# Where the weights lie against the moving rows, modulo 256 bytes, in an encoder kernel on one Trainium2 core

## The chip, the core and the metric

The kernel runs on one core of one Trainium2 chip. The metric is the device time of one execution in microseconds. TensorE multiplies and writes to PSUM, VectorE (DVE), ScalarE (ACT) and GpSimd (POOL) do the elementwise work, SyncE (SP) issues the loads. On TensorE a matmul needs its 128 x 128 weights loaded first; the profile shows the loads as a row of their own (PEld), beside the matmuls (PE).

## What is computed

Two layers of an encoder over two batches of 256 tokens, all in f32. Cut to what matters here:

```python
for l in range(DEPTH):                                   # 2 layers
    h = x + 0.5 * swiglu(rmsnorm(x), wg1, wu1, wd1)      # 1024 -> 2816 -> 1024
    p = rmsnorm(h) @ w_in                                # 1024 -> 3584
    ret = retention(...); dif = diff_attn(...)           # 4 + 4 heads
    h = h + concat([ret, dif]) @ w_out
    h = h + 0.5 * swiglu(rmsnorm(h), wg2, wu2, wd2)
    x = rmsnorm(h)
def swiglu(x, wg, wu, wd): return (silu(x @ wg) * (x @ wu)) @ wd
```

Nearly all of TensorE's work is these products of activations with weights.

## The kernel before

Activations lie transposed: 128 features on the partitions, the 512 tokens of both batches along the row. An f32 operand is split into two parts of the type that TensorE takes at full rate, `hi` (rounded, by ACT) and `lo` (the rest, by POOL or DVE). One product of a 128 x 128 weight tile with moving rows is then three matmuls, hi by hi, hi by lo and lo by hi: the function `three` (lines 771, 772, 773), and the same spread over other lines in `first_two`, `first_units` and `fresh_product`.

Two kinds of work use the weights:

- **Plain units**: all 512 tokens move past 8 (or 6) weight tiles. The two "classic" feature tiles at the head of each feed-forward part, the input and output projections and the down products of the last chunk are of this kind. At the very end some of the down products run on one batch, 256 columns at a time (`half_down`).
- **Block products**: the rest of the feed-forward part is done by a fast 2 x 2 block multiplication with seven products in place of eight. A block has seven products (`p1` to `p7`, through `fast_product`), each of 4 weight tiles by 256 moving columns by 3 matmuls, so 84 matmuls. There are 28 blocks in a feed-forward part, two parts in a layer and two layers: 112 blocks, 9408 matmuls of 256 columns. Their moving rows are the normed activations (`hg_hi`, `hg_lo`), mixtures of them (`mix_hi`, `mix_lo`), the gated activations (`a_hi`, `a_lo`) and mixtures of these (`s14_h`, `s14_l`, `s2_h`, `s2_l`; the profile writes `s_h`, `s_l`).

The weights sit in six slots of 8 tiles. Slots 0 to 3 are `w_hi` and `w_lo`, slots 4 and 5 `w_hi_x` and `w_lo_x`; `w_tiles(s, n, at_)` gives the tiles of a slot. Blocks with an even number use slots 0, 1, 2, those with an odd number 3, 4, 5. Plain units use all of them in turns. A weight tile is 512 bytes of a partition's row, a moving row of 256 tokens is 1024 bytes, so all tiles of a slot have the same address modulo 256, and so have all rows of a moving buffer. The order on every engine is written out by hand in program order; semaphores tie the engines together slot by slot. Waiting before a product is, for instance, `pe.wait_ge(g_lo, ...)` (weights' low part done by POOL) and `pe.wait_ge(x_lo, ...)` (that of a sum of weights, by DVE).

Buffers are laid out in the order in which they are declared. This gives, as address modulo 256 in the built program of before:

| buffer | modulo 256 |
|---|---|
| `hg_hi`, `hg_lo`, `a_hi`, `a_lo` | 128 |
| `w_hi`, `w_lo` (slots 0 to 3) | 128 |
| `w_hi_x`, `w_lo_x` (slots 4, 5) | 96 |
| `mix_hi`, `mix_lo`, `s14`, `s2` | 96 |

The offset of weights from moving rows, taken as weights minus moving modulo 256, is therefore 0 for `hg` and `a` by slots 0 to 3 and for the mixtures by slots 4 and 5, 32 for mixtures by slots 0 to 3, and 224 for `hg` and `a` by slots 4 and 5.

Of the kernel before, what the change touches and what calls it, by code (L numbers as in the profile page):

```python
# [30 lines left out]
F32R = mybir.dt.float32r  # L31
# [29 lines left out]
FAST = NF - CLASSIC  # L61
KH = KD // 2


# [135 lines left out]
def build(nc, x, w_gu, w_dn, w_p, w_o, par, lam_vec, table, one_hot, cossin, rel, ident_in, centre_in, y):  # L200
    with ExitStack() as ctx:
# [31 lines left out]
        blocks_r = sb("blocks_r", [P, P], F32R)  # L233
        pr = sb("pr", [P, N_PAR])
        eps = sb("eps", [P, 1])
# [403 lines left out]
        def _(pool):  # L639
# [26 lines left out]
            def lo_gate(l, f, b):  # L666

                m = index(f, b)
                pool.wait_ge(g_hi, at(g_hi, l, m + 1))
                hi, lo_ = w_tiles(FAST_SLOTS[b % 2][0])  # L670
                pool.tensor_tensor(columns(lo_), raw_tiles(RAW_AT["t", m, 0], UT), columns(hi).bitcast(F32),  # L671
                                   ALU.subtract).then_inc(g_lo, 1)
# [12 lines left out]
            def lo_differences(l, f, b):  # L685
                pool.wait_ge(t13_hi, at(t13_hi, l, index(f, b) + 1))
                hi, lo_ = w_tiles(FAST_SLOTS[b % 2][1])
                both = raw_of(b)[:, :].rearrange("p (a b) -> p a b", a=2)[:, :, 0:KH * P]
                pool.tensor_tensor(columns(lo_).rearrange("p (a b) -> p a b", a=2), both,  # L689
                                   columns(hi).rearrange("p (a b) -> p a b", a=2).bitcast(F32),  # L690
                                   ALU.subtract).then_inc(t13_lo, 1)

            def lo_b22(l, f, b):
                pool.wait_ge(b22_hi, at(b22_hi, l, index(f, b) + 1))
                hi, lo_ = w_tiles(FAST_SLOTS[b % 2][2], KH, KH)
                pool.tensor_tensor(columns(lo_), raw_block(b, 1, 1), columns(hi).bitcast(F32),
                                   ALU.subtract).then_inc(b22_lo, 1)
# [69 lines left out]
        def _(pe):  # L767
            def three(out, w, m_hi, m_lo, first, last):

                hi, lo_ = w_tiles(w[0], 1, w[1])  # L770
# [14 lines left out]
            def fresh_product(l, out, u, s, m_hi, m_lo):  # L785

                pe.wait_ge(hi_done, at(hi_done, l, u + 1))
                for k in range(UT):
                    pe.matmul(out, w_hi[:, s, k, :], m_hi[:, k, :], start=k == 0, stop=False)
                    pe.matmul(out, w_hi[:, s, k, :], m_lo[:, k, :], start=False, stop=False)  # L790
                pe.wait_ge(lo_done, at(lo_done, l, u + 1))
                for k in range(UT):
                    last = pe.matmul(out, w_lo[:, s, k, :], m_hi[:, k, :], start=False, stop=k == UT - 1)
                return last

            def first_two(l, outs, u, n0, done, between=None):
# [7 lines left out]
                for s in range(2):  # L804
                    pe.wait_ge(hi_done, at(hi_done, l, u + s + 1))
                    for k in range(EARLY):
                        if s == 0:
                            tile_hi(k)
                        pe.matmul(outs[s], w_hi[:, s, k, :], hg_hi[:, k, :], start=k == 0, stop=False)  # L809
                for s in range(2):  # L810
                    pe.wait_ge(lo_done, at(lo_done, l, u + s + 1))
                    for k in range(EARLY):
                        pe.matmul(outs[s], w_lo[:, s, k, :], hg_hi[:, k, :], start=False, stop=False)  # L813
                for s in range(2):
                    for k in range(EARLY):
                        if s == 0:
                            tile(k)
                        pe.matmul(outs[s], w_hi[:, s, k, :], hg_lo[:, k, :], start=False, stop=False)  # L818
                for s in range(2):
# [8 lines left out]
            def first_units():  # L828
# [3 lines left out]
                def high(s, k):  # L832
                    if s == 0:
                        pe.wait_ge(hg_hi_done, at(hg_hi_done, 0, k + 1))
                    pe.matmul(outs[s], w_hi[:, s, k, :], hg_hi[:, k, :], start=k == 0, stop=False)

                def moving_low(s, k):
                    if s == 0:
                        pe.wait_ge(hg_ready, at(hg_ready, 0, k + 1))
                    pe.matmul(outs[s], w_hi[:, s, k, :], hg_lo[:, k, :], start=False, stop=False)  # L840

                def weight_low(s, k, last=False):
                    return pe.matmul(outs[s], w_lo[:, s, k, :], hg_hi[:, k, :], start=False, stop=last)

# [20 lines left out]
                pe.wait_ge(hg_ready, at(hg_ready, 0, KD))  # L865
                pe.matmul(outs[0], w_hi[:, 0, KD - 1, :], hg_lo[:, KD - 1, :], start=False, stop=True).then_inc(gu_done, 1)
                moving_low(1, KD - 1)
# [375 lines left out]
        def _(act):  # L1243
# [27 lines left out]
            def hi_gate(l, f, b):  # L1271
                m = index(f, b)
                raw_wait(l, ("t", m, 0))
                slot_free(l, f, b, 0, 4 if after_first_pair(b) else 2)
                act.activation(columns(w_tiles(FAST_SLOTS[b % 2][0])[0]), raw_tiles(RAW_AT["t", m, 0], UT),  # L1275
                               ACT.Copy).then_inc(g_hi, 1)

            def hi_differences(l, f, b):
                act.wait_ge(t13_done, at(t13_done, l, index(f, b) + 1))
                slot_free(l, f, b, 1, 5 if after_first_pair(b) else 7)  # L1280
                both = raw_of(b)[:, :].rearrange("p (a b) -> p a b", a=2)[:, :, 0:KH * P]
                hi = columns(w_tiles(FAST_SLOTS[b % 2][1])[0]).rearrange("p (a b) -> p a b", a=2)
                act.activation(hi, both, ACT.Copy).then_inc(t13_hi, 1)  # L1283

            def hi_b22(l, f, b):
                raw_wait(l, ("t", index(f, b), 1))
                slot_free(l, f, b, 2, 3)
                hi, _ = w_tiles(FAST_SLOTS[b % 2][2], KH, KH)
                act.activation(columns(hi), raw_block(b, 1, 1), ACT.Copy).then_inc(b22_hi, 1)
# [12 lines left out]
            def hi_t2(l, f, b):  # L1302
                act.wait_ge(t2_done, at(t2_done, l, index(f, b) + 1))
                slot_free(l, f, b, 2, 6 if after_first_pair(b) else 4)
                act.activation(columns(w_tiles(FAST_SLOTS[b % 2][2], KH)[0]), t_sum, ACT.Copy).then_inc(x_hi, 1)

            def hi_t4(l, f, b):
# [3 lines left out]
                act.wait_ge(p_done[q], at(p_done[q], l, m + 1))  # L1311
                act.activation(columns(w_tiles(t4_slot(b), KH)[0]), t_sum, ACT.Copy).then_inc(x_hi, 1)

# [434 lines left out]
        def _(dve):  # L1748
# [111 lines left out]
            def lo_t(l, f, b, which):  # L1860
                dve.wait_ge(x_hi, at(x_hi, l, 2 * index(f, b) + which + 1))
                hi, lo_ = w_tiles(t4_slot(b) if which else FAST_SLOTS[b % 2][2], KH)
                dve.tensor_tensor(columns(lo_), t_sum, columns(hi).bitcast(F32), ALU.subtract).then_inc(x_lo, 1)
# [598 lines left out]
```

## Time and profile before

| | us |
|---|---|
| median of 3 runs | 1855.51 (1855.32 to 1855.52) |
| the profiled execution | 1855.92 |
| its span, first to last instruction | 1854.1 |
| TensorE busy with matmuls | 1840.2 |
| loads of weights on TensorE | 1709.8 |
| DVE, POOL, ACT busy | 1374.6, 1348.4, 1018.1 |

Matmuls are pipelined and their recorded ends are modelled. So the number to read is not the length of a matmul's record but the distance from its start to the start of the next: over a stretch without waits, the time from the first start to the first start behind it, divided by the matmuls in it. In the timeline starts stand to 0.01 us, so a product of 12 matmuls gives its mean to about a nanosecond.

### The profile page before, as it was taken

To read this page: it belongs to the slowest core of one execution; us is meant where nothing else is said; L and a number is where in the kernel's file an instruction comes from. 1 tells how busy PE (TensorE), PEld (TensorE's weight loads), DVE (VectorE), ACT (ScalarE), POOL (GpSimd) and SP (SyncE) were. 2 spreads that over 40 slices of the span, in tenths; PEclk is the share of its full clock that TensorE was granted. 3 is DMA by queue.
4 is the path that set the end of the run, shared out by engine and by line. 5 is a ranking of instruction groups with operands and counts; after the bars stand their busy time and mean duration, and the time that the engine had idled before them with its cause. 6 is when DMAs were issued, how large, how long until landed. Compare 5 with 4: busy or idle time off the path is not lost. (4 is left out here: it accounts for less than half of the span.)

```text
span 1854.1 us, 33605 instructions
## 1 busy us (share of the span) xinstructions
PE 1840.2 (99%) x12744; PEld 1709.8 (92%) x12744; DVE 1374.6 (74%) x2409; ACT 1018.1 (55%) x1770; POOL 1348.4 (73%) x880
## 2 busy tenths in 40 slices
PE   9999999999999999999999999999999999999998
PEld 7999999887888999999889999998778889999997
DVE  7878886656755887887688888767477478878774
ACT  7656545456435655555575465545564266555553
POOL 6988897555445898988479998855544368989873
PEclk9999999999999999999999999999999999999999
DMA  4433333232223233323234233223222133233232
GB/s 149 152 108 122 108 117 113 80 103 69 69 69 114 78 106 114 104 103 109 75 114 138 96 110 115 95 89 114 80 69 69 57 114 108 98 115 106 100 112 72
DMA packets 56461, 186.73 MB, mean 101 GB/s; under 512 B 6600, under 2 KB 10440, under 8 KB 56300
## 3 DMA queue, kind: packets, MB, share of 16 engines
q1 hardware_dynamic: 54000, 181.09, 29.3%
q10 hardware_dynamic: 2300, 3.48, 0.5%
q8 instruction: 102, 1.67, 0.4%
q14 instruction: 59, 0.48, 0.1%
HBM read 182.44 MB, written 3.15 MB: 100 GB/s over the span
## 5 line engine op out<-in xcount | busy, mean ns | idle before, releaser
L771 PE MATMUL bank<-hg_hi,w_hi 128*128 128x256 f32 (+1 forms) x1396 | 445.6, 319 | 0.0
L772 PE MATMUL bank<-hg_lo,w_hi 128*128 128x256 f32 (+1 forms) x1396 | 441.9, 317 | 0.0
L773 PE MATMUL bank<-hg_hi,w_lo 128*128 128x256 f32 (+1 forms) x1396 | 441.6, 316 | 0.0
L662 POOL TENSOR_TENSOR w_lo<-raw,w_hi 128x512 fp32r<-128x512 f32 (+1 forms) x194 | 259.6, 1361 | 218.5 <-ACT w_hi L1258 218.5
L771 PEld LDWEIGHTS bank<-hg_hi,w_hi 128*128 128x128 f32 x1396 | 265.2, 190 | 19.8 <-issue 2.7
L773 PEld LDWEIGHTS bank<-hg_hi,w_lo 128*128 128x128 f32 x1396 | 265.5, 190 | 17.5
L772 PEld LDWEIGHTS bank<-hg_lo,w_hi 128*128 128x128 f32 x1396 | 265.5, 190 | 16.8
L1338 ACT ACTIVATE bank<-bank 128x512 f32<-128x512 f32 x88 | 51.1, 581 | 251.6 <-DVE bank L1920 251.6
L1258 ACT ACTIVATE w_hi<-raw 128x1024 fp32r<-128x1024 f32 (+1 forms) x97 | 98.8, 1023 | 120.2 <-PE bank L773 95.7
L689 POOL TENSOR_TENSOR w_lo<-raw_x,w_hi 128x1024 fp32r<-128x1024 f32 x56 | 134.9, 2409 | 26.2 <-ACT w_hi L1283 26.2
L671 POOL TENSOR_TENSOR w_lo<-raw_x,w_hi 128x1024 fp32r<-128x1024 f32 x56 | 136.2, 2432 | 16.9 <-ACT w_hi L1275 16.9
L689 POOL TENSOR_TENSOR w_lo_x<-raw,w_hi_x 128x1024 fp32r<-128x1024 f32 x56 | 135.0, 2410 | 14.0 <-ACT w_hi_x L1283 14.0
L771 PE MATMUL bank<-a_hi,w_hi 128*128 128x256 f32 (+1 forms) x472 | 141.0, 299 | 0.0
L772 PE MATMUL bank<-a_lo,w_hi 128*128 128x256 f32 (+1 forms) x472 | 140.5, 298 | 0.0
L773 PE MATMUL bank<-a_hi,w_lo 128*128 128x256 f32 (+1 forms) x472 | 140.4, 298 | 0.0
L771 PE MATMUL bank<-mix_hi,w_hi_x 128*128 128x256 f32 x480 | 135.6, 283 | 1.6 <-DVE u L1889 1.6
L671 POOL TENSOR_TENSOR w_lo<-raw,w_hi 128x1024 fp32r<-128x1024 f32 x56 | 136.5, 2437 | 0.0
L771 PE MATMUL bank<-mix_hi,w_hi 128*128 128x256 f32 x480 | 135.4, 282 | 0.8 <-POOL w_lo L689 0.5
L773 PE MATMUL bank<-mix_hi,w_lo_x 128*128 128x256 f32 x480 | 135.5, 282 | 0.0
L772 PE MATMUL bank<-mix_lo,w_hi 128*128 128x256 f32 x480 | 135.2, 282 | 0.0
L772 PE MATMUL bank<-mix_lo,w_hi_x 128*128 128x256 f32 x480 | 135.1, 281 | 0.0
L773 PE MATMUL bank<-mix_hi,w_lo 128*128 128x256 f32 x480 | 134.6, 280 | 0.0
(345 smaller groups left out, 5839.5 us busy)
## 6 DMA issues: line engine op xcount, KB each, us to landing
raw<-in_w_gu SPq DMA_DIRECT2D x96, 512.0 KB, 3.9
raw_x<-in_w_gu SPq DMA_DIRECT2D x80, 512.0 KB, 4.4
raw<-in_w_p SPq DMA_DIRECT2D x56, 512.0 KB, 3.3
raw_x<-in_w_dn SPq DMA_DIRECT2D x32, 512.0 KB, 4.4
raw<-in_w_dn SPq DMA_DIRECT2D x32, 512.0 KB, 4.3
raw<-in_w_o SPq DMA_DIRECT2D x16, 512.0 KB, 3.3
raw_x<-in_w_dn SPq DMA_DIRECT2D x16, 384.0 KB, 3.9
raw<-in_w_dn SPq DMA_DIRECT2D x16, 384.0 KB, 3.4
```

The lines of the kernel that those rows point to most:

```text
L662: ins = pool.tensor_tensor(columns(lo_[:, part, :]), source[:, part.start * P:part.stop * P], columns(hi[:, part, :]).bitcast(F32), ALU.su ...
L671: pool.tensor_tensor(columns(lo_), raw_tiles(RAW_AT["t", m, 0], UT), columns(hi).bitcast(F32), ALU.subtract).then_inc(g_lo, 1)
L689: pool.tensor_tensor(columns(lo_).rearrange("p (a b) -> p a b", a=2), both, columns(hi).rearrange("p (a b) -> p a b", a=2).bitcast(F32), A ...
L771: pe.matmul(out, hi[:, 0, :], m_hi, start=first, stop=False)
L772: pe.matmul(out, hi[:, 0, :], m_lo, start=False, stop=False)
L773: return pe.matmul(out, lo_[:, 0, :], m_hi, start=False, stop=last)
L1258: act.activation(columns(hi), raw_tiles(RAW_AT["e", e], TILES_OF[e]), ACT.Copy).then_inc(hi_done, 1)
L1338: act.activation(gated, gated, ACT.Silu).then_inc(silu_done, 1)
```

## The change

The four weight buffers become two, `w` for slots 0 to 3 and `w_x` for slots 4 and 5, each with its hi part and then its lo part. `w_tiles` gets a shift: plain units use it with 16 elements (64 bytes), block products go through the new `block_tiles` with none. Small buffers are moved or added (`pr` ahead of `w`, a filler `before_w`, a filler `gap`, a spacer of 64 elements between slots 2 and 3 and at the end of a part), so that the addresses come out as meant.

```diff
+PLAIN_AT = 16
+SPACER = 64
+W_AT = (0, UT * P, 2 * UT * P, 3 * UT * P + SPACER)
+W_PART = SLOTS * UT * P + SPACER
+X_PART = 2 * UT * P
+GAP = 48
...
-        w_hi = sb("w_hi", [P, SLOTS, UT, P], F32R)
-        w_lo = sb("w_lo", [P, SLOTS, UT, P], F32R)
+        pr = sb("pr", [P, N_PAR])
+        sb("before_w", [P, 56])
+        w = sb("w", [P, 2 * W_PART + PLAIN_AT], F32R)
...
+        sb("gap", [P, GAP])
...
-            w_hi_x = sb_ffn("w_hi_x", [P, 2, UT, P], F32R)
-            w_lo_x = sb_ffn("w_lo_x", [P, 2, UT, P], F32R)
+            w_x = sb_ffn("w_x", [P, 2 * X_PART + PLAIN_AT], F32R)
...
-        def w_tiles(s, n=UT, at_=0):
-
-            hi, lo = (w_hi[:, s], w_lo[:, s]) if s < SLOTS else (w_hi_x[:, s - SLOTS], w_lo_x[:, s - SLOTS])
-            return hi[:, at_:at_ + n, :], lo[:, at_:at_ + n, :]
+        def w_tiles(s, n=UT, at_=0, shift=PLAIN_AT):
+
+            buffer, part, first = (w, W_PART, W_AT[s]) if s < SLOTS else (w_x, X_PART, (s - SLOTS) * UT * P)
+            first += shift + at_ * P
+            hi, lo = buffer[:, first:first + n * P], buffer[:, part + first:part + first + n * P]
+            return hi.rearrange("p (a b) -> p a b", b=P), lo.rearrange("p (a b) -> p a b", b=P)
+
+        def block_tiles(s, n=UT, at_=0):
+
+            return w_tiles(s, n, at_, 0)
...
             def fast_product(q, w, half, m_hi, m_lo, ks=range(KH), out=None):
 
                 for k in ks:
-                    last = three(prod[q] if out is None else out, (w, KH * half + k), m_hi[:, k, :], m_lo[:, k, :], k == 0, k == KH - 1)
+                    last = three(prod[q] if out is None else out, (w, KH * half + k), m_hi[:, k, :], m_lo[:, k, :],
+                                 k == 0, k == KH - 1, block_tiles)
```

The ACT, POOL and DVE functions that fill the slots take the same tiles. In the built program of after all moving buffers of the products (`hg`, `a`, `mix`, `s14`, `s2`) stand at 128 modulo 256, block weights at 64 in all six slots, plain weights at 128 in all six. The offset is thus 192 for every block product and 0 for every plain unit. Apart from names and source lines the instructions of every engine, their shapes, their order and their waits are those of before. Some attention buffers (`v`, `dkq`, `rkq`, `s1` to `s4`) go from 96 to 64.

## Rows read from the trace of the kernel before

**Rows 1.** The page: busy us (share) xinstructions by engine, and the granted clock.
```profile
span 1854.1 us, 33605 instructions
PE 1840.2 (99%) x12744; PEld 1709.8 (92%) x12744; DVE 1374.6 (74%) x2409; ACT 1018.1 (55%) x1770; POOL 1348.4 (73%) x880
PEclk9999999999999999999999999999999999999999
```

**Rows 2.** Waits of TensorE: engine line waited for: total us, times, longest us.
```profile
PE bank L771 <- DVE u L1889: 2.4, 3, 1.2
PE bank L835 <- ACT hg_hi L1721: 1.5, 1, 1.5
PE bank L778 <- POOL ones L640: 1.0, 1, 1.0
```

**Rows 3.** Timeline, second run of 28 blocks: first start, and the start behind it.
```profile
614.94 0.28 PE L771 MATMUL bank<-hg_hi,w_hi 128*128 128x256 f32 x1
...
894.73 0.40 PE L771 MATMUL pair<-a_hi,w_hi 128*128 128x512 f32 x1
```

**Rows 4.** Timeline, product p3 of an even block: first matmul, and the next product's.
```profile
85.77 0.28 PE L771 MATMUL bank<-hg_hi,w_hi 128*128 128x256 f32 x1
...
87.21 0.28 PE L771 MATMUL bank<-hg_hi,w_hi 128*128 128x256 f32 x1
```

**Rows 5.** Timeline, p3 of the odd block behind it, its weights in slot 5.
```profile
95.77 0.28 PE L771 MATMUL bank<-hg_hi,w_hi_x 128*128 128x256 f32 x1
...
96.60 0.28 PE L772 MATMUL bank<-hg_lo,w_hi_x 128*128 128x256 f32 x1
96.71 0.28 PE L773 MATMUL bank<-hg_hi,w_lo_x 128*128 128x256 f32 x1
96.83 0.28 PE L771 MATMUL bank<-hg_hi,w_hi_x 128*128 128x256 f32 x1
...
97.18 0.29 PE L771 MATMUL bank<-a_hi,w_hi 128*128 128x256 f32 x1
```

**Rows 6.** Timeline, p6 of an even block, mixtures by slot 2.
```profile
78.64 0.28 PE L771 MATMUL bank<-mix_hi,w_hi 128*128 128x256 f32 x1
...
80.06 0.28 PE L771 MATMUL bank<-hg_hi,w_hi 128*128 128x256 f32 x1
```

**Rows 7.** Timeline, two plain down units of 18 matmuls, then the projection.
```profile
919.94 0.39 PE L771 MATMUL pair<-a_hi,w_hi 128*128 128x512 f32 x1
...
924.03 0.40 PE L771 MATMUL pair<-a_hi,w_hi_x 128*128 128x512 f32 x1
...
928.23 1.09 PE L809 MATMUL bank<-hg_hi,w_hi 128*128 128x512 f32 x4
```

**Rows 8.** TensorE groups by form: line names shapes xcount | busy us, mean ns.
```profile
L772 PE MATMUL bank<-hg_lo,w_hi 128*128 128x256 f32 x960 | 271.7, 283 | 0.0
L772 PE MATMUL bank<-hg_lo,w_hi_x 128*128 128x256 f32 x320 | 89.2, 279 | 0.0
L772 PE MATMUL pair<-a_lo,w_hi 128*128 128x512 f32 x114 | 44.5, 390 | 0.0
L772 PE MATMUL pair<-a_lo,w_hi_x 128*128 128x512 f32 x54 | 21.4, 395 | 0.0
L772 PE MATMUL pair<-hg_lo,w_hi_x 128*128 128x512 f32 x32 | 12.7, 395 | 0.0
```

**Rows 9.** Timeline, neighbouring single matmuls of block products.
```profile
59.84 0.28 PE L772 MATMUL bank<-mix_lo,w_hi 128*128 128x256 f32 x1
59.97 0.28 PE L773 MATMUL bank<-mix_hi,w_lo 128*128 128x256 f32 x1
60.08 0.28 PE L771 MATMUL bank<-hg_hi,w_hi 128*128 128x256 f32 x1
```

**Rows 10.** Groups on POOL by form, those of one block with slots 0 to 2.
```profile
L671 POOL TENSOR_TENSOR w_lo<-raw_x,w_hi 128x1024 fp32r<-128x1024 f32 x56 | 136.2, 2432 | 16.9 <-ACT w_hi L1275 16.9
L689 POOL TENSOR_TENSOR w_lo<-raw_x,w_hi 128x1024 fp32r<-128x1024 f32 x56 | 134.9, 2409 | 26.2 <-ACT w_hi L1283 26.2
L681 POOL TENSOR_TENSOR raw_x<-raw_x 128x512 f32<-128x512 f32 x56 | 72.8, 1300 | 8.3 <-POOL w_lo L671 0.4
L683 POOL TENSOR_TENSOR raw_x<-raw_x 128x512 f32<-128x512 f32 x56 | 72.6, 1297 | 4.4
L696 POOL TENSOR_TENSOR w_lo<-raw_x,w_hi 128x512 fp32r<-128x512 f32 x56 | 72.7, 1298 | 13.1 <-ACT w_hi L1289 13.1
```

More of the change, by code:

```diff
@@ L233, in build @@
         blocks_r = sb("blocks_r", [P, P], F32R)
-        pr = sb("pr", [P, N_PAR])
         eps = sb("eps", [P, 1])
@@ L485, in t4_slot, with w_tile, w_low_tile @@
             return FAST_SLOTS[b % 2][0 if first_pair(b) else 2]
-        def w_tiles(s, n=UT, at_=0):
-            hi, lo = (w_hi[:, s], w_lo[:, s]) if s < SLOTS else (w_hi_x[:, s - SLOTS], w_lo_x[:, s - SLOTS])
-            return hi[:, at_:at_ + n, :], lo[:, at_:at_ + n, :]
+        def w_tiles(s, n=UT, at_=0, shift=PLAIN_AT):
[5 more added lines that the diff above has]
+            return w_tiles(s, n, at_, 0)
+        def w_tile(s, k):
+            return w_tiles(s, 1, k)[0][:, 0, :]
+        def w_low_tile(s, k):
+            return w_tiles(s, 1, k)[1][:, 0, :]
         def half_tokens(half):
@@ L669, in lo_gate @@
                 pool.wait_ge(g_hi, at(g_hi, l, m + 1))
-                hi, lo_ = w_tiles(FAST_SLOTS[b % 2][0])
+                hi, lo_ = block_tiles(FAST_SLOTS[b % 2][0])
                 pool.tensor_tensor(columns(lo_), raw_tiles(RAW_AT["t", m, 0], UT), columns(hi).bitcast(F32),
@@ L686, in lo_differences @@
                 pool.wait_ge(t13_hi, at(t13_hi, l, index(f, b) + 1))
-                hi, lo_ = w_tiles(FAST_SLOTS[b % 2][1])
+                hi, lo_ = block_tiles(FAST_SLOTS[b % 2][1])
                 both = raw_of(b)[:, :].rearrange("p (a b) -> p a b", a=2)[:, :, 0:KH * P]
@@ L694, in lo_b22 @@
                 pool.wait_ge(b22_hi, at(b22_hi, l, index(f, b) + 1))
-                hi, lo_ = w_tiles(FAST_SLOTS[b % 2][2], KH, KH)
+                hi, lo_ = block_tiles(FAST_SLOTS[b % 2][2], KH, KH)
                 pool.tensor_tensor(columns(lo_), raw_block(b, 1, 1), columns(hi).bitcast(F32),
@@ L767, in _, with three @@
         def _(pe):
-            def three(out, w, m_hi, m_lo, first, last):
-                hi, lo_ = w_tiles(w[0], 1, w[1])
+            def three(out, at_, m_hi, m_lo, first, last, tiles=w_tiles):
+                hi, lo_ = tiles(at_[0], 1, at_[1])
                 pe.matmul(out, hi[:, 0, :], m_hi, start=first, stop=False)
@@ L788, in fresh_product @@
                 for k in range(UT):
-                    pe.matmul(out, w_hi[:, s, k, :], m_hi[:, k, :], start=k == 0, stop=False)
-                    pe.matmul(out, w_hi[:, s, k, :], m_lo[:, k, :], start=False, stop=False)
+                    pe.matmul(out, w_tile(s, k), m_hi[:, k, :], start=k == 0, stop=False)
+                    pe.matmul(out, w_tile(s, k), m_lo[:, k, :], start=False, stop=False)
                 pe.wait_ge(lo_done, at(lo_done, l, u + 1))
                 for k in range(UT):
-                    last = pe.matmul(out, w_lo[:, s, k, :], m_hi[:, k, :], start=False, stop=k == UT - 1)
+                    last = pe.matmul(out, w_low_tile(s, k), m_hi[:, k, :], start=False, stop=k == UT - 1)
                 return last
@@ L808, in first_two @@
                             tile_hi(k)
-                        pe.matmul(outs[s], w_hi[:, s, k, :], hg_hi[:, k, :], start=k == 0, stop=False)
+                        pe.matmul(outs[s], w_tile(s, k), hg_hi[:, k, :], start=k == 0, stop=False)
                 for s in range(2):
@@ L812, in first_two @@
                     for k in range(EARLY):
-                        pe.matmul(outs[s], w_lo[:, s, k, :], hg_hi[:, k, :], start=False, stop=False)
+                        pe.matmul(outs[s], w_low_tile(s, k), hg_hi[:, k, :], start=False, stop=False)
                 for s in range(2):
@@ L817, in first_two @@
                             tile(k)
-                        pe.matmul(outs[s], w_hi[:, s, k, :], hg_lo[:, k, :], start=False, stop=False)
+                        pe.matmul(outs[s], w_tile(s, k), hg_lo[:, k, :], start=False, stop=False)
                 for s in range(2):
@@ L834, in high @@
                         pe.wait_ge(hg_hi_done, at(hg_hi_done, 0, k + 1))
-                    pe.matmul(outs[s], w_hi[:, s, k, :], hg_hi[:, k, :], start=k == 0, stop=False)
+                    pe.matmul(outs[s], w_tile(s, k), hg_hi[:, k, :], start=k == 0, stop=False)
                 def moving_low(s, k):
@@ L839, in moving_low @@
                         pe.wait_ge(hg_ready, at(hg_ready, 0, k + 1))
-                    pe.matmul(outs[s], w_hi[:, s, k, :], hg_lo[:, k, :], start=False, stop=False)
+                    pe.matmul(outs[s], w_tile(s, k), hg_lo[:, k, :], start=False, stop=False)
                 def weight_low(s, k, last=False):
-                    return pe.matmul(outs[s], w_lo[:, s, k, :], hg_hi[:, k, :], start=False, stop=last)
+                    return pe.matmul(outs[s], w_low_tile(s, k), hg_hi[:, k, :], start=False, stop=last)
                 pe.wait_ge(hi_done, at(hi_done, 0, 1))
@@ L865, in first_units @@
                 pe.wait_ge(hg_ready, at(hg_ready, 0, KD))
-                pe.matmul(outs[0], w_hi[:, 0, KD - 1, :], hg_lo[:, KD - 1, :], start=False, stop=True).then_inc(gu_done, 1)
+                pe.matmul(outs[0], w_tile(0, KD - 1), hg_lo[:, KD - 1, :], start=False, stop=True).then_inc(gu_done, 1)
                 moving_low(1, KD - 1)
@@ L1274, in hi_gate @@
                 slot_free(l, f, b, 0, 4 if after_first_pair(b) else 2)
-                act.activation(columns(w_tiles(FAST_SLOTS[b % 2][0])[0]), raw_tiles(RAW_AT["t", m, 0], UT),
+                act.activation(columns(block_tiles(FAST_SLOTS[b % 2][0])[0]), raw_tiles(RAW_AT["t", m, 0], UT),
                                ACT.Copy).then_inc(g_hi, 1)
@@ L1281, in hi_differences @@
                 both = raw_of(b)[:, :].rearrange("p (a b) -> p a b", a=2)[:, :, 0:KH * P]
-                hi = columns(w_tiles(FAST_SLOTS[b % 2][1])[0]).rearrange("p (a b) -> p a b", a=2)
+                hi = columns(block_tiles(FAST_SLOTS[b % 2][1])[0]).rearrange("p (a b) -> p a b", a=2)
                 act.activation(hi, both, ACT.Copy).then_inc(t13_hi, 1)
@@ L1287, in hi_b22 @@
                 slot_free(l, f, b, 2, 3)
-                hi, _ = w_tiles(FAST_SLOTS[b % 2][2], KH, KH)
+                hi, _ = block_tiles(FAST_SLOTS[b % 2][2], KH, KH)
                 act.activation(columns(hi), raw_block(b, 1, 1), ACT.Copy).then_inc(b22_hi, 1)
@@ L1304, in hi_t2 @@
                 slot_free(l, f, b, 2, 6 if after_first_pair(b) else 4)
-                act.activation(columns(w_tiles(FAST_SLOTS[b % 2][2], KH)[0]), t_sum, ACT.Copy).then_inc(x_hi, 1)
+                act.activation(columns(block_tiles(FAST_SLOTS[b % 2][2], KH)[0]), t_sum, ACT.Copy).then_inc(x_hi, 1)
             def hi_t4(l, f, b):
@@ L1311, in hi_t4 @@
                 act.wait_ge(p_done[q], at(p_done[q], l, m + 1))
-                act.activation(columns(w_tiles(t4_slot(b), KH)[0]), t_sum, ACT.Copy).then_inc(x_hi, 1)
+                act.activation(columns(block_tiles(t4_slot(b), KH)[0]), t_sum, ACT.Copy).then_inc(x_hi, 1)
             def copy_p1(l, f, b):
@@ L1861, in lo_t @@
                 dve.wait_ge(x_hi, at(x_hi, l, 2 * index(f, b) + which + 1))
-                hi, lo_ = w_tiles(t4_slot(b) if which else FAST_SLOTS[b % 2][2], KH)
+                hi, lo_ = block_tiles(t4_slot(b) if which else FAST_SLOTS[b % 2][2], KH)
                 dve.tensor_tensor(columns(lo_), t_sum, columns(hi).bitcast(F32), ALU.subtract).then_inc(x_lo, 1)
```

## The prediction

> **What bounds the kernel now.** I read the page's busy shares first, then TensorE's waits, then the timeline of single products. TensorE is busy for 1840.2 of 1854.1 us at full granted clock, and no other engine is above 74% [rows 1]. Its longest total of waits for one releaser is 2.4 us, the next 1.5 and 1.0 [rows 2]. So the time is a sum of distances between matmul starts, and a change that only moves addresses can act through these distances or hardly at all.
>
> The reader is to see that these distances are not all alike for matmuls of one shape. A product of 12 matmuls by 256 columns takes 1.44 us where weights and moving rows stand in one class (offset 0): 120.0 ns each [rows 4]. The same moving rows by weights at offset 224, that is 32 bytes below, take 1.41 us, 117.5 ns each [rows 5]. Mixtures by weights 32 bytes above take 1.42 us, 118.3 ns each [rows 6]. For 512 columns it is the other way round: the unit at offset 0 takes 4.09 us for 18 matmuls, 227.2 ns each, and its neighbour at offset 224 takes 4.20, 233.3 ns each [rows 7]. The groups over the whole run say the same in the length of the records, 283 against 279 ns for 256 columns and 390 against 395 for 512 [rows 8]. While one matmul streams, the next weights are loaded, so the offset decides how the two reads meet, and it costs or saves some ns a matmul.
>
> The Trainium skill speaks against this in TensorE: Matmul & The Clock Gate, Part 2 (step 1 of "Step-by-step: what each phase is for"): TensorE has two independent read ports, and "Loading the next tile's weights doesn't steal SBUF read bandwidth from the running matmul." By that rule the address of the weights would change nothing. The two neighbouring units disagree by 6.1 ns a matmul [rows 7], so I give it a small chance only, below.
>
> **The change part by part.** There are no new instructions, waits or transfers, and no order changes. Queues and semaphores are as before, so nothing is moved past anything. Three things change.
>
> Plain units in slots 4 and 5 go from offset 224 to 0. These are 512-column matmuls by `w_hi_x` and `w_lo_x`: 54 in each of the three parts with `a` and 32 in each with `hg` (54 and 32 by the counts) [rows 8], so 3 x 86 = 258. Both prices stand in the trace: 258 x (233.3 - 227.2) = 1.6 us saved [rows 7]. Nothing hides it, since TensorE does not wait there. The last half products in these slots (72 matmuls by 256 columns) go from 224 to 0 too and could lose up to 2.5 ns each [rows 4, 5], 0.2 us; I leave that out.
>
> Block products go from a mix of 0, 32 and 224 to 192 throughout. Their present mean: a run of 28 blocks, 2352 matmuls, goes from 614.94 to 894.73, 118.96 ns each [rows 3]. There are 9408, so each nanosecond is 9.4 us. No row shows an offset of 192 (64 below), so the price is bounded by the nearest rows. From below: the best offset seen, 224, gives 117.5 over a product, but inside it single distances of 0.11 us stand beside 0.12 [rows 5], and 0.11 occurs elsewhere too [rows 9]. If the pattern settled at its best distance it would be some 112 (an estimate, since a start is given to 0.01 us). From above: single distances of 0.13 occur [rows 9], and at 512 columns the step of 32 bytes cost 6.1 ns [rows 7], which on top of 120.0 gives 126.1. Between these I go by the direction in the nearest rows of the same shape: 32 bytes below gives 2.5 ns less than 0 [rows 4, 5], 32 above gives 1.7 less [rows 4, 6]. Offset 0 is the worst of the three, on both sides, so I take one more step of 32 downwards at about the same gain: 117.5 - 2.5 = 115.0. I take 115.5, since the first matmuls of a product have to settle. The saving is 9408 x (118.96 - 115.5) = 32.6 us.
>
> The same page gives a single price that no row here has: by § Back-to-back issue gap a warm matmul of 256 columns alone would start every 256/2.4 + 2.5 = 109 ns, an estimate by the page. At that floor the saving would be 9408 x (118.96 - 109) = 94 us; the sum does not use it.
>
> Attention: the buffers that change class there are read by matmuls whose operands keep the same class among themselves, or by few instructions; I cost it at nothing, with 0.5 us either way.
>
> What comes next on the path when TensorE runs faster? A block now lasts 84 x 118.96 = 9.99 us; at 115.5 it lasts 9.70. POOL needs 2.43 + 2.41 + 1.30 + 1.30 + 1.30 = 8.74 us for a block [rows 10], so it keeps up until 104 ns a matmul, apart from its smaller pieces. DVE at 74% and ACT at 55% [rows 1] have room too. Yet the waits that exist, 2.4 us for DVE's `u` [rows 2], will lengthen a little when products come closer; I give back 1 us.
>
> Sum against the profiled execution: 1855.9 - 1.6 - 32.6 + 1.0 = 1822.7. The median is 0.4 lower than that execution, so 1822.3; I say 1822.5 us.
>
> **The rivals.** They differ in what offset 192 gives, since all else is the same.
>
> *The gain ends at 32 bytes.* Two reads that no longer start in one place may gain nothing more from being further apart. Then blocks get the 117.5 of offset 224 throughout: 9408 x (118.96 - 117.5) = 13.7, with the plain 1.6 gives 1840. For it: above and below 0 the gain is much alike (1.7 and 2.5), as if any offset would do. Against it: inside the product at 224 the distances still vary [rows 5], so the meeting is not gone.
>
> *A deeper gain.* All matmuls settle at about 112: 9408 x 6.96 = 65.5 us and 1.6, so 1788. For it: single distances of 0.11 exist at several offsets. Against it: no product in the rows holds them.
>
> *Nothing changes for blocks.* This holds if the distances come from the order of reads rather than from the class, or if the moved `mix` and `s` rows take away with one hand what the weights give. Then only the plain units gain: 1855.5 - 1.6 = 1854. The rule of two independent ports, above, would come out here, at 1855.5.
>
> *Slower: the stream meets the loads once more.* At 512 columns the offset of 224 makes a load cost 6.1 ns more than offset 0 does [rows 7], with the same buffers and tiles, so going away from 0 is not a gain by itself; what matters is where, during a load, the faster stream passes it. At 192 this can fall so that each load, or one in three, is met once more. In each: 126.1 ns, 9408 x 7.1 = 67 us lost, 1921. In one of three, as the three kinds of matmul have different distances at 224 [rows 5]: 120.0 + 2.0 = 122.0, 28.6 lost, 1.6 gained, 1882. It decides from a block mean of 119.1, where the plain gain is used up. Against it: at 256 columns both sides of 0 are better than 0. For it: only two steps of 32 are known, and they disagree between the two widths.
>
> **How the numbers follow.** Forecast (113 to 117 ns) 0.40; the gain ends at 32 bytes 0.22; deeper gain 0.08; nothing for blocks 0.10; slower 0.20. Faster by over 0.2% (3.7 us, about what a measurement of this kernel can tell from no change) is 0.40 + 0.22 + 0.08 = 0.70, within it 0.10, slower 0.20. The forecast's own range is 1800 to 1837. The range for 8 in 10 takes in the forecast, the gain that ends at 32 and no change (0.72), the deeper gain down to 1788 and the mild end of the slower case; it goes from 1786 to 1866 and leaves out some 0.03 below and 0.15 above.
>
> **What would show it.** In the profile after, right: a product of 12 block matmuls takes about 1.39 us, all alike whatever its buffers, a block 9.7 us in place of 10.0; the records by 256 columns fall from 283 to about 279 ns; down units by slots 4 and 5 take 4.09 us like their neighbours, their records 390. The waits of TensorE stay under some 8 us in all. Wrong: products by 256 columns at 1.41 us (the gain ends), 1.43 (nothing) or 1.45 and more (slower), or a spread among products with one offset, which would mean that the class alone does not set the distance. If the distances fall but the span does not follow, waits for DVE's `u` or `w_lo` in front of a product have to show it.

## The result, and the profile after

| | us |
|---|---|
| before, median | 1855.51 (1855.32 to 1855.86) |
| after, median of 4 runs | 1843.78 (1842.84, 1834.49, 1844.77, 1844.71) |
| ratio, with its 95% interval | 0.9926 (0.9912 to 0.994) |
| profiled execution of after, its span | 1842.84, 1841.0 |

The kernel became faster by 11.7 us. That is inside the range and in the forecast direction, but about a third of the 33 us that were forecast, and close to the rival that ends its gain at 32 bytes (1840). The four runs of after lie 10 us apart, while those of before lay within 0.6. This spread is taken up below.

The page of after, busy us (share) xinstructions by engine and the granted clock, answers to [rows 1]:

```profile
span 1841.0 us, 33605 instructions
PE 1826.0 (99%) x12744; PEld 1695.7 (92%) x12744; DVE 1376.1 (75%) x2409; ACT 1017.6 (55%) x1770; POOL 1351.7 (73%) x880
PEclk9999999999999999999999999999999999999999
```

The counts are those of before. TensorE's busy time fell by 14.2 us, the span by 13.1, and no other engine's moved by more than 3.3. The clock is granted in full, as before, so it has no part in the difference.

TensorE's waits in after (engine, line waited for: total us, times, longest us) answer to [rows 2]:

```profile
PE bank L789 <- DVE u L1908: 2.8, 3, 1.2
PE bank L853 <- ACT hg_hi L1740: 1.9, 1, 1.9
PE bank L796 <- POOL ones L658: 1.0, 1, 1.0
```

They are the same three, 0.8 us longer in sum. This view shows only idle times of TensorE of more than 0.15 us. Shorter waits show in the timeline alone, as a longer distance between two starts, and the next view holds one that is new. As in before, the span is a sum of distances between matmul starts.

The timeline of after (start us, record us, engine, line, operation). The first line is work of DVE. The next three are the last matmul ahead of a wait for it and the first two behind it. Then follow one block product of 12 matmuls, the start of the second run of 28 blocks, another product, the end of that run, and twice 18 matmuls of plain down units, the first by slots 4 and 5. They answer to [rows 3 to 7]:

```profile
226.03 0.41 DVE L1908 TENSOR_TENSOR u<-pair,p_copy 128x256 f32<-128x256 f32 x1
226.40 0.28 PE L791 MATMUL bank<-a_hi,w 128*128 128x256 f32 x1
226.59 0.36 PE L789 MATMUL bank<-s_h,w_x 128*128 128x256 f32 x1
226.78 0.28 PE L790 MATMUL bank<-s_l,w_x 128*128 128x256 f32 x1
...
270.19 0.28 PE L789 MATMUL bank<-hg_hi,w_x 128*128 128x256 f32 x1
...
271.55 0.28 PE L789 MATMUL bank<-hg_hi,w_x 128*128 128x256 f32 x1
...
608.44 0.28 PE L789 MATMUL bank<-hg_hi,w 128*128 128x256 f32 x1
...
700.80 0.28 PE L789 MATMUL bank<-a_hi,w 128*128 128x256 f32 x1
...
702.21 0.28 PE L789 MATMUL bank<-s_h,w_x 128*128 128x256 f32 x1
...
886.10 0.40 PE L789 MATMUL pair<-a_hi,w 128*128 128x512 f32 x1
...
904.96 0.39 PE L789 MATMUL pair<-a_hi,w_x 128*128 128x512 f32 x1
...
909.04 0.39 PE L789 MATMUL pair<-a_hi,w_x 128*128 128x512 f32 x1
...
911.08 0.39 PE L789 MATMUL pair<-a_hi,w 128*128 128x512 f32 x1
...
915.16 0.39 PE L789 MATMUL pair<-a_hi,w_x 128*128 128x512 f32 x1
```

There are two distances, not one. The product from 700.80 to 702.21 takes 1.41 us, 117.5 ns a matmul to the 0.01 us of the starts; averaged over many products of its kind it is 117.8. The product from 270.19 to 271.55 takes 1.36 us, 113.3 ns. Both are products at offset 192. Which buffers are read makes no difference any more. What differs is the stretch between two waits in which the product stands: inside a stretch every product has the same distance, and it changes only where TensorE has waited. At 226.40 to 226.78 such a place is seen, with 0.19 us twice in place of 0.12: DVE's `u` ends at 226.44, and the product that needs it starts 0.15 us later. Ahead of it products take 117.8 ns, and behind it 61 products, to the end of the run at 310.99, take 113.3. This is the only stretch of the profiled execution with the short distance.

At the same three matmuls of the same run, before shows little of this wait:

```profile
228.34 0.28 PE L773 MATMUL bank<-a_hi,w_lo 128*128 128x256 f32 x1
228.46 0.31 PE L771 MATMUL bank<-s_h,w_hi_x 128*128 128x256 f32 x1
228.61 0.28 PE L772 MATMUL bank<-s_l,w_hi_x 128*128 128x256 f32 x1
```

There the distances are 0.12 and 0.15 us. In after this place has 0.19 to 0.20 us twice in all four runs of 28 blocks, and in e1 below, whose products take 120.0 ns, it has 0.12 in all four. So it is the faster products that make TensorE arrive ahead of DVE here.

The second run of 28 blocks goes from 608.44 to 886.10, 277.66 us or 118.05 ns each, against 118.96 [rows 3]. The four runs in both profiles, by the same two starts each:

| run of 28 blocks | before us | after us | less |
|---|---|---|---|
| 1 | 282.88 | 277.53 | 5.35 |
| 2 | 279.79 | 277.66 | 2.13 |
| 3 | 282.09 | 280.63 | 1.46 |
| 4 | 279.77 | 277.66 | 2.11 |
| sum | 1124.53 | 1113.48 | 11.05 |
| rest of the span | 729.57 | 727.52 | 2.05 |

Some 3.3 us of run 1 are its one stretch at 113.3 (61 x 12 matmuls by 4.5 ns). The rest of the span holds the plain units: both sets of 18 now take 4.08 us, 226.7 ns a matmul, where [rows 7] had 4.09 and 4.20.

The groups of the hi by lo line by form in after (busy us, mean ns of one) answer to [rows 8]:

```profile
L790 PE MATMUL bank<-hg_lo,w 128*128 128x256 f32 x960 | 267.9, 279 | 0.0
L790 PE MATMUL bank<-hg_lo,w_x 128*128 128x256 f32 x320 | 89.3, 279 | 0.0
L790 PE MATMUL pair<-a_lo,w 128*128 128x512 f32 x114 | 44.4, 389 | 0.0
L790 PE MATMUL pair<-a_lo,w_x 128*128 128x512 f32 x54 | 21.0, 389 | 0.0
L790 PE MATMUL pair<-hg_lo,w_x 128*128 128x512 f32 x32 | 12.4, 389 | 0.0
```

The records fell as the prediction asked for: from 283 to 279 ns at 256 columns, from 395 to 389 at 512 by slots 4 and 5. At 256 columns that sign came true although the forecast distance did not, so it could not tell the two apart. And a group's mean hides that there are two kinds of products: between 700 and 740 us the records are 279 and 280 ns long, between 260 and 300 us all of them 276, and the group shows 279.

### The profile page after: what moved, and what is told of

Same layout as the page of the kernel before. It is cut to its first block and busy times, and to the rows that moved or that the text cites. A ratio compares the mean times of both kernels' runs of the same rounds, so it can differ in the third digit from the quotient of the medians.

```text
span 1841.0 us, 33605 instructions
## 1 busy us (share of the span) xinstructions
PE 1826.0 (99%) x12744; PEld 1695.7 (92%) x12744; DVE 1376.1 (75%) x2409; ACT 1017.6 (55%) x1770; POOL 1351.7 (73%) x880
## 5 line engine op out<-in xcount | busy, mean ns | idle before, releaser
L789 PE MATMUL bank<-hg_hi,w 128*128 128x256 f32 (+1 forms) x1396 | 442.2, 317 | 0.0
L790 PE MATMUL bank<-hg_lo,w 128*128 128x256 f32 (+1 forms) x1396 | 437.8, 314 | 0.0
L791 PE MATMUL bank<-hg_hi,w 128*128 128x256 f32 (+1 forms) x1396 | 437.8, 314 | 0.0
L680 POOL TENSOR_TENSOR w<-raw,w 128x512 fp32r<-128x512 f32 (+1 forms) x194 | 258.9, 1357 | 218.2 <-ACT w L1277 218.1
L789 PEld LDWEIGHTS bank<-hg_hi,w 128*128 128x128 f32 x1396 | 262.0, 188 | 19.9 <-issue 2.7
L791 PEld LDWEIGHTS bank<-hg_hi,w 128*128 128x128 f32 x1396 | 262.0, 188 | 17.6
L790 PEld LDWEIGHTS bank<-hg_lo,w 128*128 128x128 f32 x1396 | 261.8, 188 | 16.8
L707 POOL TENSOR_TENSOR w<-raw_x,w 128x1024 fp32r<-128x1024 f32 x56 | 135.2, 2415 | 26.4 <-ACT w L1302 26.4
L689 POOL TENSOR_TENSOR w<-raw_x,w 128x1024 fp32r<-128x1024 f32 x56 | 136.5, 2438 | 16.2 <-ACT w L1294 15.4
L707 POOL TENSOR_TENSOR w_x<-raw,w_x 128x1024 fp32r<-128x1024 f32 x56 | 136.2, 2431 | 14.2 <-ACT w_x L1302 14.2
L789 PE MATMUL bank<-a_hi,w 128*128 128x256 f32 (+1 forms) x472 | 139.9, 296 | 0.2 <-DVE a_lo L1866 0.2
L790 PE MATMUL bank<-a_lo,w 128*128 128x256 f32 (+1 forms) x472 | 138.9, 294 | 0.0
L791 PE MATMUL bank<-a_hi,w 128*128 128x256 f32 (+1 forms) x472 | 138.9, 294 | 0.0
L789 PE MATMUL bank<-mix_hi,w_x 128*128 128x256 f32 x480 | 134.4, 280 | 1.9 <-DVE u L1908 1.9
L789 PE MATMUL bank<-mix_hi,w 128*128 128x256 f32 x480 | 134.3, 280 | 1.0 <-POOL w L707 0.5
L791 PE MATMUL bank<-mix_hi,w 128*128 128x256 f32 x480 | 133.9, 279 | 0.0
L791 PE MATMUL bank<-mix_hi,w_x 128*128 128x256 f32 x480 | 133.9, 279 | 0.0
```

What stands on the lines that cost most here:

```text
L680: ins = pool.tensor_tensor(columns(lo_[:, part, :]), source[:, part.start * P:part.stop * P], columns(hi[:, part, :]).bitcast(F32), ALU.su ...
```

## The experiments

Three theories. Theory 1: the offset of the weights from the moving rows, modulo 256 bytes, sets the distance. Theory 2: what after gains comes from all moving rows standing in one class, whatever the weights' offset. Theory 3, formed from after's two distances: an offset allows a few steady distances, and the restart behind a wait picks one that holds until the next wait; 3a and 3b are forms of it that the expectation of e9 sets out.

Each experiment is after with its constants changed. The moving rows and all buffers behind the weights stay where they are. Except in e5, plain units keep offset 0 and only the block products' weights move against the rows; e9 adds a wait. Each time stands beside one of before from the same batch, and e1 to e10 are one execution each. Before itself moved from 1855.3 to 1858.3, in the last batch alone from 1855.45 to 1858.32, so single executions that differ by less than some 3 us are not told apart. At an offset with two distances one execution can be further off: those of after lie 10 us apart, those of offset 64 (e11) 14.

### Offset 0 (e1)

```diff
-PLAIN_AT = 16
+PLAIN_AT = 0
-GAP = 48
+GAP = 64
-        sb("before_w", [P, 56])
+        sb("before_w", [P, 72])
```

> The changed kernel with the block weights at offset 0 in place of 192; plain weights stay at 0, moving rows at 128. Theory 1 (the offset of weights from moving rows sets the distance between matmul starts): blocks settle at the 120.0 ns of offset 0 seen before, 9408 x (120.0 - 118.96) = 10 us more than before, less 1.6 for the plain units: about 1864 us. Theory 2 (the gain came from bringing all moving rows into one class, whatever the weights' offset): blocks keep the 117.8 ns of the changed kernel, about 1844 us.

Measured: 1863.97 us, before 1855.44. The timeline of e1, a product and the second run of 28 blocks:

```profile
617.05 0.28 PE L789 MATMUL bank<-hg_hi,w 128*128 128x256 f32 x1
...
700.58 0.28 PE L789 MATMUL bank<-a_hi,w 128*128 128x256 f32 x1
...
702.02 0.28 PE L789 MATMUL bank<-s_h,w 128*128 128x256 f32 x1
...
899.30 0.40 PE L789 MATMUL pair<-a_hi,w 128*128 128x512 f32 x1
```

The product takes 1.44 us, 120.0 ns, and so does nearly every product away from a wait; the whole run is 282.25 us, 120.01 ns. With the moving rows placed as in after and only the weights' offset changed, the kernel is slower than before by 8.5 us. That is the 1864 of theory 1, and theory 2 falls.

### Offset 224, one step of 32 (e2)

```diff
-PLAIN_AT = 16
+PLAIN_AT = 8
-GAP = 48
+GAP = 56
-        sb("before_w", [P, 56])
+        sb("before_w", [P, 64])
```

> Block weights at offset 224 (32 bytes below the moving rows), plain at 0. Theory 1: the 117.5 ns that products at 224 had before, now in all blocks, about 1841 us, with distances that vary inside a product as they did there (0.11 beside 0.12 us). Theory 2: 117.8 ns and all alike, 1844 us.

Measured: 1837.27 us, before 1855.44. A product of e2 in its second run:

```profile
881.87 0.28 PE L789 MATMUL bank<-hg_hi,w_x 128*128 128x256 f32 x1
...
883.27 0.28 PE L789 MATMUL bank<-hg_hi,w_x 128*128 128x256 f32 x1
```

It takes 1.40 us, and the mean of such products is 116.7 ns; nearly all steady products of this execution have it. Neither theory had this distance: theory 1 expected 117.5 with distances that vary inside a product, theory 2 117.8. The step of 32 is at least as good as the step of 64 in after, outside after's one short stretch: the further 2.5 ns that the prediction added for the second step are not there. At 224 the rows of before gave 117.5 [rows 5], in products between others at offset 0 and 32.

### Offset 64, the same distance on the other side (e3)

```diff
-PLAIN_AT = 16
+PLAIN_AT = 48
-GAP = 48
+GAP = 16
-        sb("before_w", [P, 56])
+        sb("before_w", [P, 24])
```

> Block weights at offset 64, as far above the moving rows as 192 is below. Theory 1: another steady distance than at 192; 32 above gave 118.3 and 32 below 117.5, so 118 to 119 ns and 1845 to 1854 us if above is a little worse throughout. Theory 2: 117.8 ns, 1844 us.

Measured: 1831.32 us, before 1855.44. One product of run 2 and one of run 4 in the timeline of e3:

```profile
851.02 0.28 PE L789 MATMUL bank<-mix_hi,w_x 128*128 128x256 f32 x1
...
852.38 0.28 PE L789 MATMUL bank<-hg_hi,w 128*128 128x256 f32 x1
...
1700.21 0.28 PE L789 MATMUL bank<-a_hi,w 128*128 128x256 f32 x1
...
1701.63 0.28 PE L789 MATMUL bank<-s_h,w_x 128*128 128x256 f32 x1
```

They take 1.36 and 1.42 us. These are after's two distances, 113.3 and 117.8, at an offset that mirrors after's; only the share differs. Both theories missed: theory 1 had 118 to 119 ns and 1845 us or more, theory 2 117.8 and 1844. That an offset has one distance of its own is refuted with it. Count the restarts behind waits that lead into a steady stretch of three products or more: in e3 12 of 22 led to the short distance, and in after 1 of 18. Run 2 with mostly short stretches took 269.76 us (114.69 ns), run 4 with mostly long ones 277.61. So the 7.9 us between two runs of the same blocks in one execution go with the distances of their stretches.

### Offset 128 (e4)

```diff
-PLAIN_AT = 16
+PLAIN_AT = 32
-GAP = 48
+GAP = 32
-        sb("before_w", [P, 56])
+        sb("before_w", [P, 40])
```

> Block weights at offset 128, the farthest there is modulo 256. If the gain grows with the distance of the two reads (theory 1a), below 117 ns a matmul and below 1836 us; if the offset 192 is a best place of its own (theory 1b), 118 ns or more and 1846 us or more. Theory 2: 117.8 ns, 1844 us.

Measured: 1855.85 us, before 1855.44. Products take between 118.2 and 119.1 ns in most stretches, with a mean of 118.7, and stand at 120.0 in others, the last 183 products of run 1 among them. The distance farthest from 0 is no gain at all over the mix of before, so theory 1a falls. The numbers that 1b gave are met, but 192 is not a best place of its own, since 64 was faster (e3).

### Plain units at 192 as well (e5)

```diff
-        def w_tiles(s, n=UT, at_=0, shift=PLAIN_AT):
+        def w_tiles(s, n=UT, at_=0, shift=0):
```

> The changed kernel with the plain weights at offset 192 too (the part of the change that gives plain units an offset of their own is undone). Theory 1 (offset and width set the distance): plain 512-column matmuls, some 2600 of them, leave the 227 ns of offset 0; if 192 acts on them as 224 does (233.3), 2600 x 6.1 = 16 us more than the changed kernel, 1850 to 1860 us with blocks at 118. Rival (plain units are indifferent to steps of 64 bytes): 1834 to 1845 us as the changed kernel.

Measured: 1851.28 us, before 1858.19. 18 matmuls of plain units in e5:

```profile
904.70 0.39 PE L789 MATMUL pair<-a_hi,w 128*128 128x512 f32 x1
...
908.82 0.39 PE L789 MATMUL pair<-a_hi,w 128*128 128x512 f32 x1
```

They take 4.12 us, 228.9 ns, against 226.7 in after. The time lies in theory 1's range, but the cost was put too high: 192 does not act on 512 columns as 224 does. The block products are as in after's long stretches (117.8). The kernel gains 6.9 us on before where after gained 11.7. Of the difference some 5 us are the plain units, by the 2.2 ns and the 2196 matmuls of 512 columns on the three lines (732 on each). Another 3.3 are the stretch at 113.3, which this execution doesn't have. The half products at the end go the other way: 256 columns at 192 took 113.3 ns there up to a wait (84 matmuls from 1823.87 to 1833.39) and 117.8 behind it, against 120.0 in after. So the part of the change that keeps plain units at offset 0 is worth its lines, and the two widths want different offsets.

### Steps of 16 bytes (e6, e7, e8) and offset 96 (e10)

e6, e7 and e8 put the blocks' tiles four numbers further into their slots; here the one at 208, the other two with other constants as well. e10 changes constants alone, as e1 to e4 do.

```diff
+BLOCK_AT = 4
...
-            return w_tiles(s, n, at_, 0)
+            return w_tiles(s, n, at_, BLOCK_AT)
```

> Block weights at offset 208, between 192 (118 or 113.4 ns, whichever a stretch falls into) and 224 (116.5 ns, always). Theory 3 (at some offsets the two reads lock in one of two ways, and which one depends on the moment at which a stretch starts after a wait): one or two steady distances out of 113.4, 116.5 and 118, so 1808 to 1846 us, with changes of distance only where TensorE waited. Rival (the distance falls smoothly with the offset and the two values at 192 are disturbance from other engines): between 116.5 and 118 ns, 1837 to 1845 us, and changes of distance anywhere.

> Block weights at offset 176, on the other side of 192. Theory 3: steady stretches again, each with one distance from its first matmul behind a wait to the next wait; which one cannot be told beforehand, 1808 to 1856 us. Rival (smooth): between the 118 ns of 192 and the 118.8 of 128, 1844 to 1852 us.

> Block weights at offset 48, 16 bytes short of 64, which had more stretches at 113.4 ns than 192. Theory 3: steady stretches, one or two distances, 1808 to 1846 us. Rival (smooth, rising from 64 towards the 120 of offset 0): 118 to 119 ns throughout, 1844 to 1855 us.

> Block weights at offset 96, between 64 (113.4 or 118 ns) and 128 (119 to 120). Theory 3: one or two steady patterns; which cannot be told from the neighbours, 1808 to 1856 us. A smooth rise from 64 to 128 would give 116 to 119 ns, 1830 to 1852 us.

Measured: 208 gave 1846.73, 176 gave 1848.37 and 48 gave 1869.61, with before at 1858.19; 96 gave 1852.61 with before at 1857.13. At 48 one product of run 2 and one of run 3:

```profile
800.21 0.29 PE L790 MATMUL bank<-a_hi,w 128*128 128x256 f32 x1
...
801.69 0.29 PE L790 MATMUL bank<-a_hi,w 128*128 128x256 f32 x1
...
1100.93 0.28 PE L790 MATMUL bank<-hg_hi,w 128*128 128x256 f32 x1
...
1102.35 0.28 PE L790 MATMUL bank<-mix_hi,w 128*128 128x256 f32 x1
```

The 12 matmuls take 1.48 us (123.3 ns) and 1.42 us (118.3). Some 144 products in run 2, and as many in run 4, have the long distance; that is what makes this kernel the slowest of all, 11.4 us above before, although 64, only 16 bytes away, is the fastest. 208 has stretches at 116.7 and at 120.0, 176 at 118.1 alone, 96 at 117.3, 118.7 and 120.0. In all of them a stretch keeps its distance from wait to wait, as theory 3 has it. Its numbers did not hold: 120.0 was not on its list for 208, the time there is just past its range, and at 48 both its range and the rival's were missed. At 176 the times do not tell theory 3 from the smooth rival. Between neighbouring offsets there is no trend.

### A wait more in each block, at offset 64 (e9)

e3 with one wait more, on product 3 in front of product 1 of the next block. The product waited for is TensorE's own of the block before, so the pipeline drains, and no result is changed.

```diff
                 if b:
                     pe.wait_ge(p1_copied, at(p1_copied, l, m))
+                    pe.wait_ge(p_done[3], at(p_done[3], l, m))
```

> Offset 64 as before (113.4 or 118 ns by stretch), and TensorE waits ahead of each block's first product until the last product of the block before has drained: a hole of some 0.1 us in every block but the opening pairs, 100 of them, about 10 us. Theory 3a (each restart behind a hole draws one of the two distances anew, and nothing else does): blocks of 113.4 and of 118 ns alternate irregularly, each with one distance from its first products to its last. Rival 3b (the distance is set by the place in the program, or by what the other engines do beside it): the long stretches keep one distance across the holes. The time is 1831 + 10 us, give or take 15 by the draw.

Measured: 1863.2 us, before 1857.13 in the median of 9. Two blocks in a row in the timeline of e9, with the added wait in front of each and behind the second:

```profile
1566.70 0.28 PE L791 MATMUL bank<-hg_hi,w 128*128 128x256 f32 x1
1567.13 0.36 PE L789 MATMUL bank<-hg_hi,w 128*128 128x256 f32 x1
1567.32 0.28 PE L790 MATMUL bank<-hg_lo,w 128*128 128x256 f32 x1
...
1576.62 0.28 PE L791 MATMUL bank<-hg_hi,w_x 128*128 128x256 f32 x1
1577.04 0.36 PE L789 MATMUL bank<-hg_hi,w 128*128 128x256 f32 x1
1577.24 0.28 PE L790 MATMUL bank<-hg_lo,w 128*128 128x256 f32 x1
...
1586.90 0.28 PE L791 MATMUL bank<-hg_hi,w 128*128 128x256 f32 x1
1587.33 0.36 PE L789 MATMUL bank<-hg_hi,w 128*128 128x256 f32 x1
1587.52 0.28 PE L790 MATMUL bank<-hg_lo,w 128*128 128x256 f32 x1
```

From 1567.32 to 1576.62 there are 82 distances in 9.30 us, 113.4 ns each; from 1577.24 to 1586.90 82 in 9.66 us, 117.8 each. The next block is at 113.3 again. Of the added restarts 85 stand between two steady stretches of three products or more, and all 85 changed the distance. At the waits that were there already 2 changed it and 5 did not. So the distance changes at the restart, as 3a has it, and holds to the next restart. But it is no lottery: the same hole turned each distance into the other every time, which neither form expected. Blocks in turn use other slots, so one could put the change down to the slots; but block 3, counted from 0, has 113.3 in runs 1 and 4 and 117.8 in runs 2 and 3. The time is above the expected one because a hole costs more than was thought: 0.43 us from start to start and 0.19 behind it, where a distance is 0.12, in 92 blocks. That is some 0.39 us each, 36 us in place of 10.

### Offsets 64 and 224 once more, timed (e11, e12)

The kernels of e3 and e2, unchanged, in one batch with before (1857.13, median of 9).

> Offset 64 timed in five rounds. By theory 3 its runs differ among themselves by the draw, as those of the changed kernel did (1834 to 1845): between 1806 (all stretches at 113.4 ns) and 1845 us (all at 118), median near 1830; ratio to the kernel before about 0.985. Where the offset alone sets the distance, all runs agree within 2 us.

> Offset 224 timed in five rounds. All stretches of its one look had 116.5 ns, so theory 3 with a single distance at 224 gives runs that agree within 2 us, at about 1837 us, ratio 0.990; with a second distance that the one look did not fall into, runs differ by several us.

| offset | median | runs | ratio to before, 95% |
|---|---|---|---|
| 64 | 1832.71 | 1824.97 to 1838.96 (5) | 0.986 (0.9835 to 0.9885) |
| 224 | 1840.47 | 1838.89 to 1844.85 (4) | 0.9913 (0.99 to 0.9927) |

Offset 64 beats before and, by ratios against before whose intervals do not meet (0.9885 and 0.9912), after too; the two were not timed in one batch. Its runs lie 14 us apart, as theory 3 wants of an offset with two distances that are both often met: in the profile of e11 6 of 20 restarts led to 113.3, 14 to 117.8. Offset 224 is not told from after (0.9913 against 0.9926, the intervals overlap). Its second trace shows that it has a second distance too: the last 61 products of run 2 and 39 of run 3 at 117.8 beside 116.7.

## Why the prediction was right in direction and wrong in size

**What bounds the kernel: right.** The span followed the distances between starts, those at waits included: 11.05 us in the four block runs and 2.05 elsewhere make the 13.1 us between the spans.

**Plain units, 1.6 us: right.** 226.7 ns by slots 4 and 5, their neighbours' distance, and 2.05 us less outside the blocks. e5 shows the same effect with the other sign. The 0.2 us for the last half products at 120.0 were lost as said.

**Block products, 32.6 us: the step that failed.** The bounds held and the end chosen did not: "I take one more step of 32 downwards at about the same gain: 117.5 - 2.5 = 115.0. I take 115.5". That made a line out of two points. Over nine offsets there is none (means over stretches between waits; at 128 the products of a block vary from 118.2 to 119.1):

| offset | steady distances at 256 columns, ns |
|---|---|
| 0 | 120.0 |
| 48 | 117.8, 118.3, 123.3 |
| 64 | 113.3, 117.8 |
| 96 | 117.3, 118.7, 120.0 |
| 128 | 118.7, 120.0 |
| 176 | 118.1 |
| 192 (after) | 113.3, 117.8 |
| 208 | 116.7, 120.0 |
| 224 | 116.7, 117.8 |

At 192 almost every stretch took 117.8. The forecast of 115.5 lies between the two distances of this offset and belongs to neither. By size: products in which no distance is over 0.15 us have a mean of 118.87 ns in before and 117.41 in after, which over 9408 matmuls is 13.7 us, 10.4 for 117.8 in place of the mix and 3.3 for the one stretch at 113.3. Longer distances at waits took 2.7 us of it back, which leaves the 11.05 us.

The points of the line were not clean either. [rows 5] is a product at 224 between products at other offsets. At its very end before runs half products at 224 for themselves:

```profile
1828.04 0.28 PE L771 MATMUL bank<-a_hi,w_hi_x 128*128 128x256 f32 x1
...
1832.24 0.28 PE L771 MATMUL bank<-a_hi,w_hi 128*128 128x256 f32 x1
```

These 36 matmuls take 4.20 us, 116.7 ns each, the distance of e2. With 116.7 in place of 117.5 the same line would have asked for still more, so the step to 64 bytes failed, and not the reading alone. The rival that ended the gain at 32 bytes had 117.5 and 13.7 us, near in number. Its reason is only half right: more distance does not buy more in the stretches at 117.8, yet the 113.3 that it excludes does occur at 192.

**The deeper gain.** "No product in the rows holds them", it said of the single distances of 0.11. In after 61 products do, at 113.3, and in e3 most of run 2. A steady distance below that of 224 does exist, as one of two, and it is 113.3 and not 112.

**"All alike whatever its buffers": right, and not enough.** Each stretch is uniform over `hg`, `a`, mixtures and both sets of slots. But the prediction also named the sign that would refute it, "a spread among products with one offset, which would mean that the class alone does not set the distance", and that sign is there. It can also account for the runs: with 9408 matmuls and 4.5 ns between the distances, all stretches long or all short is 42 us apart, and the run of 1834.49 is about 10 us below the others, which is 2300 matmuls, a quarter of all, at the short distance. That run has no trace here, so this last reading is worked out and not shown.

**That the address changes nothing: falls.** e1, e3 and e8 run the same instructions in the same order with only the weights' addresses moved, and take 1863.97, 1831.32 and 1869.61 us. The prediction drew the rival from the sentence in the Trainium skill, TensorE: Matmul & The Clock Gate, Part 2 (step 1 of "Step-by-step: what each phase is for"), by which loading the next weights takes no read bandwidth from the running matmul, and gave it a small chance. These runs contradict what was drawn from the sentence; whether a load takes read bandwidth they do not show.

**Waits, 1.0 us given back: right in kind, too small.** The three longest grew by 0.8 us. With the short ones, those for DVE's `u` among them, the block runs lost 2.7 us. POOL's bound of 104 ns was never near.

**Slower: did not happen at 192, but is real.** At 0 and 48 uniform offsets are slower than before by 8.5 and 11.4 us, so the chance of 0.20 was no formality. The times are those of one execution each.

**What stays open.** What picks the distance at a restart. In e9 one kind of hole turned each distance into the other 85 times out of 85; at the kernel's own waits both changes and repeats occur, and 192 nearly always takes 117.8 where 64 takes either. Why the distances have these values is not shown either: the traces give starts, not reads, so that two reads meet, as the prediction has it, stays its guess. And e1 to e12 move the weights alone, with the rows at 128 throughout, so they don't separate the offset from the weights' own address. For the offset speaks before: weights at one address, 128, gave 120.0 ns with rows at 128 [rows 4] and 118.3 with rows at 96 [rows 6], though among products at other offsets. That 256 bytes is the period was not tested.

## What to carry to other kernels

Where TensorE is busy all the time and loads weights for each matmul, the addresses of weights and moving rows against each other can be worth tuning; here it was 0.7 to 1.4 per cent. Sweep them by measurement and by width of matmul, since one offset's price says nothing of the next one's. Read the distance from start to start, stretch by stretch between waits, and not from a mean over all. If two distances show at one offset, time several executions before you rank kernels by it, and treat every wait on TensorE as a place that may change the pace behind it as well as cost its own length. Look for such waits in the distances: a faster product brings TensorE to waits that it did not meet before, and short ones may stand in no list of idle times.

## What the hardware showed that was not expected

- Matmuls of one shape with one offset run at one of two steady distances, 113.3 or 117.8 ns at 192 and 64, and keep it for up to 82 products until TensorE next waits.
- A hole of 0.43 us in front of a block at offset 64 switched between the two 85 times out of 85.
- 16 bytes in the address of the weights moved the kernel from 24.1 us below before (1831.32 against 1855.44 at offset 64, where executions lie 14 us apart) to 11.4 us above it (1869.61 against 1858.19 at 48).
- The two widths want opposite placements: at 512 columns offset 0 has 226.7 ns, 192 has 228.9 and 224 has 233.3 [rows 7]. At 256 columns offset 0 has 120.0 and is worse than 192 or 224 in every stretch seen.
